# Router logits made inside the norm's block, rotary rows padded to 128 partitions, token rows in plain order

## The chip, the cores and the metric

The kernel runs on one core of one Trainium2 chip. The metric is the device time of one execution in microseconds (us), from the start of the program to its end. Lower is better.

## What is computed

Two layers on 512 latent tokens and 256 context tokens of width 1024. Layer 0 mixes tokens by retention, layer 1 by latent attention; a mixture of experts follows each. Cut to what the change touches:

```python
# ahead of every mixture of experts
h = modulate(rmsnorm(x, norm_ffn[i]), shift, scale)     # (N, 1024), N = 768, then 512
s = jax.nn.sigmoid((h @ router_w).astype(jnp.float32))  # (N, 64)
... top 8 of 64 experts per token, weights from s
gu = lax.ragged_dot(h[tok], w_gu, sizes)                # each expert reads the rows of its tokens
# attention of layer 1: 8 heads, 128 plain and 64 rotary columns for each query and key
s = jnp.einsum('bqhd,bkhd->bhqk', q, k)                 # (128 + 64) deep
p = jax.nn.softmax(s, axis=-1)
```

## The kernel before, in words

The program is a sequence of blocks; a block ends when all engines have ended in it. TensorE (PE) works on tiles of 128 tokens, 6 in layer 0 and 4 in layer 1. The blocks around the change are these.

- **`norm_modulate`** (L225), called by `expert_layer` (L1607). Per tile, VectorE (DVE) multiplies x by 1/rms and the scale into `scaled_x` (L316) and adds the shift (L321), which also permutes: it writes `h` column p*4+k of each half to place k*128+p, so a write of one float in every 512 bytes. SyncE (SP) stores `h` to DRAM (L271) as soon as it is ready, PE turns it in eight 128x128 transposes (L339), ScalarE (ACT) copies it from PSUM to `hT` (L289). `h` and `turned` have two buffers each. The router's weights are loaded in the same block (L267) and waited for by SP alone.
- **`route`** (L911). SP issues the load of the shared expert's weights `sh_gu` at the block's start (L999). PE first makes the logits of all tiles, eight matmuls each with 64 moving columns (L1031), ACT takes the sigmoid (L1078), and DVE picks experts from it (L1123 on). PE's order goes on: `gate_up(0)` and `gate_up(1)` of the shared expert (L1038, behind a wait for `sh_gu`), then the ranks (L1048, behind the mask from DVE), and the rest of DVE's picks waits for these ranks.
- **`experts`** (L1250) loops over blocks of 128 (token, expert) pairs. GpSimd (POOL) gathers rows of `h` from DRAM (L1331), PE turns them (L1375, eight transposes), ACT and DVE split the turned rows and the weights into high and low parts (L1430, L1488, L1434, L1492, L1441, L1496), and PE multiplies in three passes (L80 to L82). `prod` of a block comes from DVE (L1500), is turned by PE (L1392) and multiplied again. The weights of the next expert are loaded by SP into two raw buffers, each issue waiting until DVE has split the old content. Because `h` lies permuted in DRAM, each of the eight transposes reads 128 adjacent floats of a row.
- **`attention`** (L2002). For each head and each of four query tiles PE makes scores in two pieces of 512 and 256 keys: the plain part `qnT` by `knT` (L2137), then the rotary part `qrT` by `krT` over 64 partitions (L2138). DVE takes the maximum (L2266), ACT the exponent, DVE normalises, PE turns the probabilities (L2146). After four tiles PE multiplies by the values (L2155). In between PE turns the next head's rows (L2125 for `qn` and `qr`, L2128 for `kn`). The block starts with loads of constants, for which DVE waits before it stages head 0 (L2061).

In a transpose call the data is the stationary operand: for `qr`, 64 wide, the load of weights is shown as 128x64 and the matmul's moving side as 128x128. The lines that set the order:

```python
for kk in range(KD):                                                   # L1375, experts
    mm = pe.transpose(turn_ps[:, kk * P:(kk + 1) * P], rows[:, j, kk * P:(kk + 1) * P], ident[:])
...
with pe.Fori(0, last) as i:
    for j in range(2):
        turn_rows(i + 1, j)
        turn_prod(i, j)
        gate_up(i + j, 1 - j)
        down(i, j)
```

Of the kernel before, what the change touches and what calls it, by code (L numbers as in the profile page):

```python
# [22 lines left out]
P = 128  # L23
D = 1024
# [200 lines left out]
def norm_modulate(k, ident, layer, which, norm_w, mod_dram, tiles, x_sb, hT, hT_lo=None, x_dram=None, h_dram=None, prefetch=(), by_row=False):  # L225
# [6 lines left out]
    n = len(tiles)  # L232
    t0 = tiles[0]
    streams = sorted({int(t >= TC) for t in tiles})
    with ExitStack() as ctx:
# [9 lines left out]
        scaled_x = k.sb(ctx, "scaled_x", [P, D]) if by_row else None  # L245
        turned = k.ps(ctx, "turned", [P, 2, D])
        x_in, scale_in, shift_in = [k.sem("ctx_in"), k.sem("x_in")], k.sem("scale_in"), k.sem("shift_in")
        squares, ms_ready, root_ready, rinv_ready = k.sem("squares"), k.sem("ms_ready"), k.sem("root_ready"), k.sem("rinv_ready")
        scale_ready, scaled, h_ready = k.sem("scale_ready"), k.sem("scaled"), k.sem("h_ready")
        h_turned, hT_ready, lo_ready = k.sem("h_turned"), k.sem("hT_ready"), k.sem("lo_ready")  # L250
# [4 lines left out]
        def _(sp):  # L255
            if x_dram is not None:
                sp.dma_start(x_sb[:, 0:TC], x_dram[0].rearrange("b (t p) d -> p (b t) d", p=P)).then_inc(x_in[0], 16)
                sp.dma_start(x_sb[:, TC:T], x_dram[1].rearrange("b (t p) d -> p (b t) d", p=P)).then_inc(x_in[1], 16)
# [9 lines left out]
            if h_dram is not None:  # L268
                for i, t in enumerate(tiles):
                    sp.wait_ge(h_ready, i + 1)  # L270
                    sp.dma_start(h_dram[i * P:(i + 1) * P, :], h[:, i % 2]).then_inc(h_out[i % 2], 16)  # L271
                for j in range(2):
                    sp.wait_ge(h_out[j], 16 * (n // 2))
            if prefetch:
                sp.wait_ge(prefetched, 16 * len(prefetch))

        @block.scalar
        def _(act):
            for i, t in enumerate(tiles):
                if x_dram is not None and t in (0, TC):  # L280
                    act.wait_ge(x_in[t // TC], 16)
                if i:
                    act.wait_ge(squares, i)
                act.activation(square[:], x_sb[:, t], ACT.Square, accum_out=ms[:, t:t + 1]).then_inc(squares, 1)
            act.wait_ge(ms_ready, 1)
            act.activation(root[:, t0:T], mse[:, t0:T], ACT.Sqrt).then_inc(root_ready, 1)
            for i, t in enumerate(tiles):
                act.wait_ge(h_turned, i + 1)
                act.activation(hT[:, :, i * P:(i + 1) * P], turned[:, i % 2].rearrange("p (k m) -> p k m", k=KD),  # L289
                               ACT.Copy).then_inc(hT_ready, 1)  # L290

        @block.vector
        def _(dve):
            def split(i):
                dve.wait_ge(hT_ready, i + 1)
                at = slice(i * P, (i + 1) * P)
                dve.tensor_tensor(hT_lo[:, :, at], turned[:, i % 2].rearrange("p (k m) -> p k m", k=KD), hT[:, :, at].bitcast(F32),
                                  ALU.subtract).then_inc(lo_ready, 1)

# [9 lines left out]
            for i, t in enumerate(tiles):  # L309
                s = int(t >= TC)  # L310
                if i >= 2:
                    dve.wait_ge(h_turned, i - 1)
                    if h_dram is not None:
                        dve.wait_ge(h_out[i % 2], 16 * (i // 2))
                plain = scaled_x[:] if by_row else h[:, i % 2]
# [4 lines left out]
                if by_row:  # L320
                    dve.tensor_tensor(h[:, i % 2].rearrange("q (s k p) -> q s p k", s=2, p=P), plain.rearrange("q (s p k) -> q s p k", s=2, p=P),  # L321
                                      shift[:, s].rearrange("q (s p k) -> q s p k", s=2, p=P), ALU.add).then_inc(h_ready, 1)
                else:
                    dve.tensor_tensor(plain, plain, shift[:, s], ALU.add).then_inc(h_ready, 1)
                if by_row:
                    dve.wait_ge(h_ready, i + 1)
                if hT_lo is not None and i:
                    split(i - 1)
            if hT_lo is not None:
                split(n - 1)  # L330
# [580 lines left out]
def route(k, ident, layer, hT, x_sb, tiles, book, mod_dram, rw, bias, lower, stock):  # L911
# [18 lines left out]
    with ExitStack() as ctx:  # L930
# [22 lines left out]
        s = k.sb(ctx, "s", [P, n, E])  # L953
# [26 lines left out]
        logits = bank[:, 0, 0:n * E].rearrange("p (t e) -> p t e", t=n)  # L980
# [10 lines left out]
        made, logits_ready, s_ready, mask_ready, ranks_ready, slots_ready = (  # L991
            k.sem(x) for x in ("made", "logits_ready", "s_ready", "mask_ready", "ranks_ready", "slots_ready"))
# [4 lines left out]
        def _(sp):  # L997
            for s in range(2):
                sp.dma_start(w_gu[:, s * KD // 2:(s + 1) * KD // 2], a["sh_w_gu"][layer].rearrange("(s p k) n -> s p k n", s=2, p=P)[s]).then_inc(gu_in, 16)  # L999
            sp.dma_start(w_down[:], a["sh_w_down"][layer].rearrange("(k p) n -> p k n", p=P)).then_inc(down_in, 16)  # L1000
            for s in streams:
                sp.dma_start(gate[:, s], mod_dram[s, layer][5 * D:6 * D].partition_broadcast(P)).then_inc(gate_in, 16)
# [25 lines left out]
        def _(pe):  # L1028
            for t in range(n):
                for kk in range(KD):  # L1030
# [1368 lines left out]
```

## Time and profile before

| | us |
|---|---|
| median of 3 runs | 3421.33 |
| lowest and highest run | 3412.57, 3430.79 |
| the profiled execution, its own time | 3428.8 |
| span in its profile, first to last instruction | 3427.1 |
| PE busy | 2993.3 (87% of the span) |
| DVE busy | 2187.0 (64%) |
| ACT busy | 1639.2 (48%) |
| POOL busy | 889.6 (26%) |
| mean granted TensorE clock | 0.931 |

How to read it: a time of the profile counts from the first instruction of the span. Layer 0's `norm_modulate` and `route` lie at 1102 to 1241 us, its expert loop at 1242 to about 2040; attention at 2248 to 2505; layer 1's norm and route at 2565 to 2662 and its expert loop to about 3355. PE is TensorE's matmuls, PEld its loads of stationary operands, which overlap them. A granted clock of 0.50 is the lower of the two levels, 1.2 GHz; 1.00 is 2.4 GHz. A float32 matmul call may be shown as two instructions (x96 for 48 calls).

### The profile page before, as it was taken

Reading aid. Unit: us, or ns where it says so; the run is one execution under the profiler, and the core shown is the slowest. Engines: PE = TensorE matmul, PEld = TensorE weight load, DVE = VectorE, ACT = ScalarE, POOL = GpSimd, SP = SyncE. Lnnn points to the kernel's source line nnn. Section 1 sums busy time; section 2 is a strip of 40 time slices with the busy share of each in tenths; the row PEclk is TensorE's granted clock in tenths of the full one; section 3 lists DMA queues with packets and bytes.
Section 4 is the critical chain, followed back from the end, with each engine's and each line's share of the span. In section 5 each row is a group of like instructions: output and inputs, shape, how many; then the busy total and the mean of one; then the engine's idle time right before and its main releaser. Section 6 shows DMA issues by size and latency. Waiting matters only on the chain. (4 is left out here: it accounts for less than half of the span.)

```text
span 3427.1 us, 43820 instructions
## 1 busy us (share of the span) xinstructions
PE 2993.3 (87%) x14952; PEld 2290.1 (67%) x14952; DVE 2187.0 (64%) x2532; ACT 1639.2 (48%) x1917; POOL 889.6 (26%) x737
## 2 busy tenths in 40 slices
PE   6999999989978869999999956868878799999991
PEld 2986969869656548777777744324455587777771
DVE  3553644536332669888988867332236798888896
ACT  2222222222121238877878746123322688778881
POOL 0000000000000013566555530023200335666650
PEclk7999999999989789999999988879987899999996
DMA  5441522414051339999999966100023699999995
GB/s 180 133 124 53 152 80 89 129 47 143 25 203 59 116 143 377 388 368 381 390 383 382 387 255 242 52 5 0 0 72 148 252 388 354 366 375 371 353 349 234
DMA packets 200085, 732.49 MB, mean 214 GB/s; under 512 B 34700, under 2 KB 81078, under 8 KB 140838
## 3 DMA queue, kind: packets, MB, share of 16 engines
q1 hardware_dynamic: 142712, 633.64, 50.1%
q0 software_dynamic: 44016, 88.98, 6.8%
q10 hardware_dynamic: 13248, 8.39, 0.8%
q8 instruction: 72, 1.18, 0.1%
q14 instruction: 37, 0.30, 0.0%
HBM read 708.77 MB, written 89.21 MB: 233 GB/s over the span
## 5 line engine op out<-in xcount | busy, mean ns | idle before, releaser
L1488 DVE TENSOR_TENSOR gu_lo<-raw_gu,gu_hi 128x2048 fp32r<-128x2048 f32 x288 | 659.7, 2292 | 120.9 <-ACT gu_hi L1430 119.0
L1430 ACT ACTIVATE gu_hi<-raw_gu 128x2048 fp32r<-128x2048 f32 x288 | 551.6, 1917 | 236.9 <-DMA raw_gu<-in_exp_w_gu 214.9
L80 PE MATMUL bank<-gu_hi,xT_hi 128*128 128x512 f32 x1152 | 469.7, 408 | 6.6 <-DVE gu_lo L1488 6.5
L80 PE MATMUL bank<-w_hi,hT_hi 128*128 128x256 f32 x1536 | 444.5, 289 | 17.1 <-issue 9.8
L81 PE MATMUL bank<-gu_lo,xT_hi 128*128 128x512 f32 x1152 | 456.5, 396 | 0.0
L82 PE MATMUL bank<-gu_hi,xT_lo 128*128 128x512 f32 x1152 | 456.3, 396 | 0.0
L82 PE MATMUL bank<-w_hi,hT_lo 128*128 128x256 f32 x1536 | 438.3, 285 | 0.0
L81 PE MATMUL bank<-w_lo,hT_hi 128*128 128x256 f32 x1536 | 435.8, 284 | 0.0
L1331 POOL DMA_INDIRECT rows<-h,from_row x144 | 334.3, 2322 | 122.8 <-POOL from_row L1328 121.9
L1492 DVE TENSOR_TENSOR down_lo<-raw_down,down_hi 128x2048 fp32r<-128x2048 f32 x144 | 330.2, 2293 | 37.0 <-ACT down_hi L1434 24.2
L1343 POOL DMA_INDIRECT y<-y,to_row x144 | 192.1, 1334 | 553.7 <-ACT y L1454 530.1
L80 PEld LDWEIGHTS bank<-w_hi,hT_hi 128*128 128x128 f32 x1536 | 294.0, 191 | 35.4 <-issue 27.8
L81 PEld LDWEIGHTS bank<-w_lo,hT_hi 128*128 128x128 f32 x1536 | 295.9, 193 | 0.0
L82 PEld LDWEIGHTS bank<-w_hi,hT_lo 128*128 128x128 f32 x1536 | 292.4, 190 | 0.0
L1434 ACT ACTIVATE down_hi<-raw_down 128x2048 fp32r<-128x2048 f32 x144 | 277.2, 1925 | 1.8 <-DMA raw_down<-in_exp_w_down 1.7
L80 PEld LDWEIGHTS bank<-gu_hi,xT_hi 128*128 128x128 f32 x1152 | 217.5, 189 | 57.0 <-DVE gu_lo L1488 10.5
L82 PEld LDWEIGHTS bank<-gu_hi,xT_lo 128*128 128x128 f32 x1152 | 217.1, 188 | 53.0
L81 PEld LDWEIGHTS bank<-gu_lo,xT_hi 128*128 128x128 f32 x1152 | 217.9, 189 | 45.5
L80 PE MATMUL bank<-down_hi,prodT_hi 128*128 128x512 f32 x576 | 227.6, 395 | 3.3 <-DVE prodT_lo L1505 3.3
L82 PE MATMUL bank<-down_hi,prodT_lo 128*128 128x512 f32 x576 | 227.6, 395 | 0.0
L81 PE MATMUL bank<-down_lo,prodT_hi 128*128 128x512 f32 x576 | 227.4, 395 | 0.0
L1339 POOL COPY to_row<-row_of 128x1 uint32 (+1 forms) x144 | 213.8, 1485 | 0.1
(331 smaller groups left out, 4840.2 us busy)
## 6 DMA issues: line engine op xcount, KB each, us to landing
raw_gu<-in_exp_w_gu SPq DMA_DIRECT2D x288, 1024.0 KB, 15.4
raw_down<-in_exp_w_down SPq DMA_DIRECT2D x144, 1024.0 KB, 15.0
ada<-in_ada_w SPq DMA_DIRECT2D x80, 512.0 KB, 3.7
picked<-y SPq DMA_DIRECT2D x20, 2048.0 KB, 14.2
w<-in_ret_w_in SPq DMA_DIRECT2D x32, 1024.0 KB, 5.9
ada<-in_ada_w SPq DMA_DIRECT2D x4, 2048.0 KB, 18.1
raw_wo<-in_ret_w_o SPq DMA_DIRECT2D x8, 1024.0 KB, 5.0
oT<-oT ACTq DMA_DIRECT2D x24, 256.0 KB, 2.6
```

The costliest lines, as they stand in the source:

```text
L80: pe.matmul(out, hi, w_hi, start=first, stop=False)
L81: pe.matmul(out, hi, w_lo, start=False, stop=False)
L82: return pe.matmul(out, lo, w_hi, start=False, stop=final)
L1331: pool.indirect_dma_start(rows[:, j], None, h_dram, bass.IndirectOffsetOnAxis(ap=from_row[:, j:j + 1], axis=0), bounds_check=h_dram.shape[ ...
L1339: pool.tensor_copy(to_row[:, j:j + 1], row_of[:, 1, bass.ds(b, 1)]).then_inc(to_ready, 1)
L1343: pool.indirect_dma_start(y_dram, bass.IndirectOffsetOnAxis(ap=to_row[:, j:j + 1], axis=0), y[:, j], None, bounds_check=book.picks - 1, oo ...
L1430: act.activation(gu_hi[:, j, s * HK:(s + 1) * HK], raw_gu[:, j, s], ACT.Copy).then_inc(gu_hi_ready[s], 1)
L1434: act.activation(down_hi[:, j], raw_down[:, j], ACT.Copy).then_inc(down_hi_ready, 1)
L1488: dve.tensor_tensor(gu_lo[:, j, at], raw_gu[:, j, s], gu_hi[:, j, at].bitcast(F32), ALU.subtract).then_inc(gu_ready[s], 1)
L1492: dve.tensor_tensor(down_lo[:, j], raw_down[:, j], down_hi[:, j].bitcast(F32), ALU.subtract).then_inc(down_ready, 1)
```

## The change

- `norm_modulate` makes the logits: after the transposes of tile i, PE makes the logits of tile i-1 into a PSUM tile of the norm's block, the last tile's after all transposes. The first of them waits for the router's weights. ACT takes the sigmoid at the block's end into `score`, a tile that `route` receives. `route` has no logits and no sigmoid.
- `h` isn't permuted: the shift is added in place, in plain order, and `scaled_x` is gone. The transposes of `norm_modulate` and of `experts` read every fourth float of a half row (`by_rows`), a step of 16 bytes, so that `hT` and `turn_ps` hold what they held.
- `krT` and `qrT` have 128 partitions. DVE sets the upper 64 of both to zero at the start of `attention`, PE waits for it before the first scores, and the rotary matmul runs over 128 partitions.

```diff
+HK = KD // 2
+def by_rows(x):
+    return x.rearrange("q (s p k) -> q s k p", s=2, p=P)
+
-def norm_modulate(k, ident, layer, which, norm_w, mod_dram, tiles, x_sb, hT, hT_lo=None, x_dram=None, h_dram=None, prefetch=(), by_row=False):
+def norm_modulate(k, ident, layer, norm_w, mod_dram, tiles, x_sb, hT, h_dram, rw, score, prefetch):
...
-        scaled_x = k.sb(ctx, "scaled_x", [P, D]) if by_row else None
         turned = k.ps(ctx, "turned", [P, 2, D])
+        logits = k.ps(ctx, "logits", [P, n, E])
...
         @block.scalar
...
                 act.activation(hT[:, :, i * P:(i + 1) * P], turned[:, i % 2].rearrange("p (k m) -> p k m", k=KD),
                                ACT.Copy).then_inc(hT_ready, 1)
+            act.wait_ge(logits_ready, n)
+            act.activation(score[:], logits[:], ACT.Sigmoid)
...
                 if i >= 2:
                     dve.wait_ge(h_turned, i - 1)
-                    if h_dram is not None:
-                        dve.wait_ge(h_out[i % 2], 16 * (i // 2))
-                plain = scaled_x[:] if by_row else h[:, i % 2]
+                    dve.wait_ge(h_out[i % 2], 16 * (i // 2))
+                plain = h[:, i % 2]
                 dve.scalar_tensor_tensor(plain, x_sb[:, t], rinv[:, t:t + 1], scale[:, s], ALU.mult, ALU.mult).then_inc(scaled, 1)
...
-                if by_row:
-                    dve.tensor_tensor(h[:, i % 2].rearrange("q (s k p) -> q s p k", s=2, p=P), plain.rearrange("q (s p k) -> q s p k", s=2, p=P),
-                                      shift[:, s].rearrange("q (s p k) -> q s p k", s=2, p=P), ALU.add).then_inc(h_ready, 1)
...
+                dve.tensor_tensor(plain, plain, shift[:, s], ALU.add).then_inc(h_ready, 1)
...
         @block.tensor
         def _(pe):
-            for i in range(n):
+            def turn(i):
                 pe.wait_ge(h_ready, i + 1)
                 if i >= 2:
-                    pe.wait_ge(hT_ready if hT_lo is None else lo_ready, i - 1)
+                    pe.wait_ge(hT_ready, i - 1)
                 for kk in range(KD):
-                    mm = pe.transpose(turned[:, i % 2, kk * P:(kk + 1) * P], h[:, i % 2, kk * P:(kk + 1) * P], ident[:])
+                    mm = pe.transpose(turned[:, i % 2, kk * P:(kk + 1) * P], by_rows(h[:, i % 2])[:, kk // HK, kk % HK], ident[:])
                 mm.then_inc(h_turned, 1)
+
+            def score_tile(i):
+                if i == 0:
+                    pe.wait_ge(prefetched, 16 * len(prefetch))
+                pe.wait_ge(hT_ready, i + 1)
+                for kk in range(KD):
+                    mm = pe.matmul(logits[:, i], hT[:, kk, i * P:(i + 1) * P], rw[:, kk, :], start=(kk == 0), stop=(kk == KD - 1))
+                mm.then_inc(logits_ready, 1)
+
+            for i in range(n):
+                turn(i)
+                if i:
+                    score_tile(i - 1)
+            score_tile(n - 1)

-def route(k, ident, layer, hT, x_sb, tiles, book, mod_dram, rw, bias, lower, stock):
+def route(k, ident, layer, hT, x_sb, tiles, book, mod_dram, s, bias, lower, stock):
...
         @block.tensor
         def _(pe):
-            for t in range(n):
-                for kk in range(KD):
-                    mm = pe.matmul(logits[:, t], hT[:, kk, t * P:(t + 1) * P], rw[:, kk, :], start=(kk == 0), stop=(kk == KD - 1))
-            mm.then_inc(logits_ready, 1)
-
...
         @block.scalar
         def _(act):
-            act.wait_ge(logits_ready, 1)
-            act.activation(s[:], logits, ACT.Sigmoid).then_inc(s_ready, 1)
-
...
-            dve.wait_ge(s_ready, 1)
             then(dve.tensor_tensor(sel[:], s[:], bc(bias[:], [P, n, E], [1]), ALU.add))
...
                 for kk in range(KD):
-                    mm = pe.transpose(turn_ps[:, kk * P:(kk + 1) * P], rows[:, j, kk * P:(kk + 1) * P], ident[:])
+                    mm = pe.transpose(turn_ps[:, kk * P:(kk + 1) * P], by_rows(rows[:, j])[:, kk // HK, kk % HK], ident[:])
                 mm.then_inc(turned, 1)
...
-        qnT, qrT = k.sb(ctx, "qnT", [P, 2, SEQ]), k.sb(ctx, "qrT", [ROPE, 2, SEQ])
+        qnT, qrT = k.sb(ctx, "qnT", [P, 2, SEQ]), k.sb(ctx, "qrT", [P, 2, SEQ])
...
-                    mm = pe.matmul(score_ps[t % 2][:, lo:hi], qrT[:, j, t * P:(t + 1) * P], krT[0:ROPE, lo:hi], start=False, stop=True)
+                    mm = pe.matmul(score_ps[t % 2][:, lo:hi], qrT[:, j, t * P:(t + 1) * P], krT[:, lo:hi], start=False, stop=True)
...
+            pe.wait_ge(padded, 2)
             scores(0, 0, 0)
...
+            dve.memset(krT[ROPE:P], 0.0).then_inc(padded, 1)
+            dve.memset(qrT[ROPE:P], 0.0).then_inc(padded, 1)
             dve.wait_ge(rows_in, 80)
...
-            krT = k.sb(heads, "krT", [ROPE, T * P])
+            krT = k.sb(heads, "krT", [P, T * P])
```

## Rows read from the trace of the kernel before

**Rows 1.** Stretches: us, busy PE, PEld, DVE, ACT, POOL, PEclk, DMA share, GB/s.

```profile
1137.00:1157.00 20.00, 20.00 (x96) 20.00 (x95) 0.00 (x0) 0.93 (x1) 1.55 (x8) 0.50 0.56 211
...
1300.00:1400.00 100.00, 100.00 (x489) 82.09 (x488) 91.82 (x65) 84.91 (x75) 38.10 (x42) 1.00 1.00 393
```

**Rows 2.** Timeline of PE in the two expert loops: start us, us, instructions, idle before.

```profile
1282.29 1.04 PE L1375 MATMUL bank<-ident,rows 128*128 128x128 f32 x8
...
1405.70 1.03 PE L1375 MATMUL bank<-ident,rows 128*128 128x128 f32 x8
...
1508.31 0.44 PE L1392 MATMUL bank<-ident,prod 128*128 128x128 f32 x2 [0.48 <-DVE prod L1500]
...
1999.05 1.03 PE L1375 MATMUL bank<-ident,rows 128*128 128x128 f32 x8
...
2702.53 1.03 PE L1375 MATMUL bank<-ident,rows 128*128 128x128 f32 x8
...
3336.38 1.03 PE L1375 MATMUL bank<-ident,rows 128*128 128x128 f32 x8
```

**Rows 3.** Groups by line over 1250 to 3345: busy us, mean ns, idle before, releasers.

```profile
L1430 ACT ACTIVATE gu_hi<-raw_gu 128x2048 fp32r<-128x2048 f32 x286 | 547.9, 1917 | 225.9 <-DMA raw_gu<-in_exp_w_gu 214.9 <-PEq L930 10.7
...
L80 PEld LDWEIGHTS bank<-gu_hi,xT_hi 128*128 128x128 f32 x1144 | 216.0, 189 | 56.6 <-DVE gu_lo L1488 10.5
...
L1375 PEld LDWEIGHTS bank<-ident,rows 128*128 128x128 f32 x1152 | 137.3, 143 | 64.4 <-DMA rows<-h,from_row 37.1 <-issue 8.1
```

**Rows 4.** Groups by line of DVE, 1100 to 1240: strided and adjacent operands.

```profile
L321 DVE TENSOR_TENSOR h<-scaled_x,shift 128x1024 f32<-128x1024 f32 x6 | 11.6, 1939 | 0.2
L316 DVE SCALAR_TENSOR_TENSOR scaled_x<-x,rinv,scale 128x1024 f32<-128x1024 f32 x6 | 7.7, 1286 | 0.2
L1220 DVE TENSOR_TENSOR x<-x,gated 128x1024 f32<-128x1024 f32 x6 | 7.3, 1225 | 0.2
...
L1128 DVE TENSOR_TENSOR gs<-best 128x48 f32<-128x48 f32 x1 | 0.2, 244 | 0.0
...
L1172 DVE TENSOR_TENSOR start<-end,nblk 128x64 f32<-128x64 f32 x1 | 0.2, 225 | 0.0
```

**Rows 5.** Timeline of norm and route, layer 0; last, DMA issues, KB, median us.

```profile
1116.85 1.97 PE L339 MATMUL turned<-ident,h 128*128 128x128 f32 x8 [16.09 <-DVE h L321]
...
1136.68 20.71 PE L1031 MATMUL bank<-router_w,hT 128*128 128x64 f32 x96 [1.37 <-PEq L235]
...
1157.18 15.55 PE L1038 MATMUL bank<-sh_gu,hT 128*128 128x512 f32 x32
...
1172.57 0.19 PE L1048 MATMUL bank<-mask_bf,before 128*128 128x64 bf16 x1
...
1173.36 7.11 PE L1038 MATMUL bank<-sh_gu,hT 128*128 128x512 f32 x16
...
h<-h SPq DMA_DIRECT2D x6, 512.0 KB, 2.6
sh_gu<-in_sh_w_gu SPq DMA_DIRECT2D x2, 1024.0 KB, 5.8
```

**Rows 6.** Timeline of PE in attention: one tile's scores and the next instruction.

```profile
2370.54 1.02 PE L2137 MATMUL bank<-knT,qnT 128*128 128x512 f32 x2
2371.49 1.12 PE L2138 MATMUL bank<-krT,qrT 64*128 64x512 f32 x2
2372.54 0.70 PE L2137 MATMUL bank<-knT,qnT 128*128 128x256 f32 x2
2373.17 0.70 PE L2138 MATMUL bank<-krT,qrT 64*128 64x256 f32 x2
2373.80 0.44 PE L2128 MATMUL bank<-ident,kn 128*128 128x128 f32 x2
```

**Rows 7.** DVE's first work in attention (timeline), and the memset in the expert blocks (lines).

```profile
2253.70 0.96 DVE L2061 TENSOR_TENSOR kn<-kv,rk 128x768 f32<-128x768 f32 x1 [5.63 <-DMA sin<-const_mla_sin]
...
L1347 POOL MEMSET rows<- 128x2048 f32 x2 | 3.6, 1805 | 176.3 <-issue 176.3
```

More of the change, by code:

```diff
@@ L221, in _ @@
             split(T - 1)
-def norm_modulate(k, ident, layer, which, norm_w, mod_dram, tiles, x_sb, hT, hT_lo=None, x_dram=None, h_dram=None, prefetch=(), by_row=False):
+HK = KD // 2
+def by_rows(x):
+    return x.rearrange("q (s p k) -> q s k p", s=2, p=P)
+def norm_modulate(k, ident, layer, norm_w, mod_dram, tiles, x_sb, hT, h_dram, rw, score, prefetch):
     nc = k.nc
     n = len(tiles)
+    which = 3
     t0 = tiles[0]
@@ L267, in _ @@
                 sp.dma_start(dst, src).then_inc(prefetched, 16)
-            if h_dram is not None:
[L269 to L275, printed above, removed]
+            for i, t in enumerate(tiles):
+                sp.wait_ge(h_ready, i + 1)
+                sp.dma_start(h_dram[i * P:(i + 1) * P, :], h[:, i % 2]).then_inc(h_out[i % 2], 16)
+            for j in range(2):
+                sp.wait_ge(h_out[j], 16 * (n // 2))
+            sp.wait_ge(prefetched, 16 * len(prefetch))
         @block.scalar
@@ L279, in _ @@
             for i, t in enumerate(tiles):
-                if x_dram is not None and t in (0, TC):
-                    act.wait_ge(x_in[t // TC], 16)
                 if i:
@@ L319, in _ @@
                     dve.wait_ge(shift_in, 16 * len(streams))
-                if by_row:
-                    dve.tensor_tensor(h[:, i % 2].rearrange("q (s k p) -> q s p k", s=2, p=P), plain.rearrange("q (s p k) -> q s p k", s=2, p=P),
-                                      shift[:, s].rearrange("q (s p k) -> q s p k", s=2, p=P), ALU.add).then_inc(h_ready, 1)
[L323 to L330, printed above, removed]
+                dve.tensor_tensor(plain, plain, shift[:, s], ALU.add).then_inc(h_ready, 1)
         @block.tensor
         def _(pe):
-            for i in range(n):
+            def turn(i):
                 pe.wait_ge(h_ready, i + 1)
                 if i >= 2:
-                    pe.wait_ge(hT_ready if hT_lo is None else lo_ready, i - 1)
+                    pe.wait_ge(hT_ready, i - 1)
                 for kk in range(KD):
-                    mm = pe.transpose(turned[:, i % 2, kk * P:(kk + 1) * P], h[:, i % 2, kk * P:(kk + 1) * P], ident[:])
+                    mm = pe.transpose(turned[:, i % 2, kk * P:(kk + 1) * P], by_rows(h[:, i % 2])[:, kk // HK, kk % HK], ident[:])
                 mm.then_inc(h_turned, 1)
+            def score_tile(i):
[10 more added lines that the diff above has]
+            score_tile(n - 1)
 def reached(s, i):
@@ L952, in route @@
         unused = k.sb(ctx, "unused", [P, NB])
-        s = k.sb(ctx, "s", [P, n, E])
         sel = k.sb(ctx, "sel", [P, n, E])
@@ L979, in route @@
         bank = k.ps(ctx, "bank", [P, 8, NC])
-        logits = bank[:, 0, 0:n * E].rearrange("p (t e) -> p t e", t=n)
         counts = bank[:, 0, n * E:(n + 1) * E]
@@ L990, in route @@
         numbered, at_block_ready, at_place_ready, distance_ready, table_done, expert_out = k.sem("numbered"), k.sem("at_block_ready"), k.sem("at_place_ready"), k.sem("distance_ready"), k.sem("table_done"), k.sem("expert_out")
-        made, logits_ready, s_ready, mask_ready, ranks_ready, slots_ready = (
-            k.sem(x) for x in ("made", "logits_ready", "s_ready", "mask_ready", "ranks_ready", "slots_ready"))
+        made, mask_ready, ranks_ready, slots_ready = (
+            k.sem(x) for x in ("made", "mask_ready", "ranks_ready", "slots_ready"))
         step, expert_ready = k.sem("step"), k.sem("expert_ready")
@@ L997, in _ @@
         def _(sp):
-            for s in range(2):
-                sp.dma_start(w_gu[:, s * KD // 2:(s + 1) * KD // 2], a["sh_w_gu"][layer].rearrange("(s p k) n -> s p k n", s=2, p=P)[s]).then_inc(gu_in, 16)
+            for half in range(2):
+                sp.dma_start(w_gu[:, half * KD // 2:(half + 1) * KD // 2], a["sh_w_gu"][layer].rearrange("(s p k) n -> s p k n", s=2, p=P)[half]).then_inc(gu_in, 16)
             sp.dma_start(w_down[:], a["sh_w_down"][layer].rearrange("(k p) n -> p k n", p=P)).then_inc(down_in, 16)
-            for s in streams:
-                sp.dma_start(gate[:, s], mod_dram[s, layer][5 * D:6 * D].partition_broadcast(P)).then_inc(gate_in, 16)
+            for stream in streams:
+                sp.dma_start(gate[:, stream], mod_dram[stream, layer][5 * D:6 * D].partition_broadcast(P)).then_inc(gate_in, 16)
             sp.wait_ge(expert_ready, 1)
@@ L1616, in expert_layer @@
             bias = k.sb(normed, "router_bias", [P, E])
+            score = k.sb(normed, "score", [P, n, E])
             lower = k.sb(normed, "lower", [P, NG, NG])
@@ L1621, in expert_layer @@
                      (lower[:], k.c["lower"].rearrange("p (g f) -> p g f", g=NG)))
-            norm_modulate(k, ident, layer, 3, k.a["norm_ffn"][layer], mod_dram, tiles, x_sb=x_sb, hT=hT, h_dram=h_dram, prefetch=loads, by_row=True)
-            route(k, ident, layer, hT, x_sb, tiles, book, mod_dram, rw, bias, lower, stock)
+            norm_modulate(k, ident, layer, k.a["norm_ffn"][layer], mod_dram, tiles, x_sb, hT, h_dram, rw, score, loads)
+            route(k, ident, layer, hT, x_sb, tiles, book, mod_dram, score, bias, lower, stock)
         experts(k, ident, layer, book, h_dram, y_dram, stock)
@@ L2027, in attention @@
         rows_in = k.sem("rows_in")
-        passed = k.sem("passed")
+        passed, padded = k.sem("passed"), k.sem("padded")
         step, staged, head_turned, head_out = k.sem("step"), k.sem("staged"), k.sem("head_turned"), k.sem("head_out")
@@ L2205, in copy_head @@
                 else:
-                    act.activation(qrT[:, j], head_ps[0:ROPE], ACT.Copy, scale=float(QK) ** -0.5).then_inc(head_out, 1)
+                    act.activation(qrT[0:ROPE, j], head_ps[0:ROPE], ACT.Copy, scale=float(QK) ** -0.5).then_inc(head_out, 1)
             def exps(i, j, t):
```

13 lines of the change are left out of this document (2 added, 11 removed).

## The prediction

> **What bounds the kernel now.** I read the busy shares by stretch first. In the logits stretch PE is busy all the time, at a granted clock of 0.50, and DVE does nothing; early in the expert loop PE is busy 100% at clock 1.00 and the DMA share is 1.00 as well [rows 1]. So two stretches must be told apart in the expert loops, and I took the timeline of PE there. From 1282.29 to 1405.70 us 13 blocks pass, 9.49 us each, without a wait: PE is the bound. Over the whole loop of layer 0, to 1999.05, there are 72 blocks in 716.8 us, 9.96 us each; in layer 1 64 blocks from 2702.53 to 3336.38, 9.90 us each [rows 2]. What PE waits for in the later blocks is `prod` from DVE, 0.48 us in the block shown [rows 2], and the groups by line say where that comes from: ACT waited 214.9 us for raw weights [rows 3]. So a later block is bound by transfers, with PE only 0.4 to 0.5 us behind. Last came the timelines of the norm, the route and attention, which the change edits.
>
> **The norm and the route.** Per tile DVE takes 1.29 us for the scaling and 1.94 us for the permuting add [rows 4], 3.3 us with the hand-over, and PE's eight transposes lie beside it: 1.97 us from first start to last end, some 0.21 us from start to start [rows 5]. An add of the same shape on adjacent floats takes 1.23 us [rows 4], so DVE drops to 2.6 us a tile. Ahead of tile i it also waits for the store of tile i-2, as it did; a store lands 2.6 us after its issue [rows 5] and now has the 2.6 us of one tile for it, so this wait costs 0.1 to 0.3 us a tile, beside PE. But PE now has 1.7 us of transposes and one tile's logits, (1157.18 - 1136.68) / 6 = 3.42 us [rows 5], together 5.1 us. PE becomes the bound of the norm's block. What follows is counted from the moment when `h` of the second tile is ready, itself 1.4 us earlier (two adds at 0.7).
>
> Before, with n tiles: n-2 DVE periods of 3.3, last turn, copy and block end 3.5, n times 3.42 of logits, then `gate_up(0)`. That is 37.2 us for n = 6 and 23.8 for n = 4. After: 1.7, n-2 times 5.12, two tiles of logits 6.8, and 0.9 for sigmoid and block end: route starts 29.9 or 19.5 us later. Here the cover that hid a transfer is gone. SP issues `sh_gu` at the route's start, and its two parts land 5.8 us after issue by the median [rows 5], and the second comes behind the first; I take 7 us for both. Before, 20.5 us of logits covered that. Now `gate_up(0)`, which stands ahead of the ranks in PE's order, waits for it: 36.9 and 26.5 us, less the 1.4. So layer 0 gains 1.7 us and layer 1 loses 1.3. DVE's path to the mask (12 us) stays beside the two `gate_up` calls: from `gate_up(0)` to the ranks 15.4 us pass [rows 5], begun at the low clock, and now begun behind an idle PE. I add 1.4 us for a later rise in two layers: +1 in all. The table load of the sigmoid goes behind the last copy, beside PE's last logits: nothing, and 1.3 us on the path if it isn't there. The wait for the router's weights costs nothing, since they are issued over 10 us ahead of the first logits; POOL's queue has no part in this.
>
> **The rotary rows.** One tile's scores go 2370.54, 2371.49, 2372.54, 2373.17, 2373.80: 0.95, 1.05, 0.63 and 0.63 us between starts, 3.26 in all [rows 6]. In an unbroken stream of 128 rows, 16 instructions of 512 columns take 7.11 us up to the last one's end, 0.43 from start to start [rows 5]; 256 columns take half. That would be 0.86, 0.86, 0.43 and 0.43, sum 2.58. The excess sits wherever the array goes from 128 to 64 rows or back, about 0.2 us each time. With 128 rows everywhere 0.68 us a tile should go, and 32 tiles make 21.8 us. All of PE's scores are on the path, since it waits only at fixed chains behind them. Some of DVE's normalised probabilities will now come later than PE asks for them; I allow 1.5 us for that. I take -20. Bounds: 0 if the excess has another cause, -30 if the five tiles that ran at half clock also run at the full one. The two memsets have 1792 floats a partition, at POOL's 1.8 us for 2048 [rows 7] under 1.6 us, inside DVE's 5.63 us wait for constants [rows 7]: nothing; uncovered it would be 1.6.
>
> **The strided loads.** No row shows PE with such a load. Each of the 1152 expert transposes now loads its stationary operand with one float from every 16 bytes. Below, 0: the load takes 143 ns and a transpose goes every 0.108 us with the load beside the matmul [rows 2, 3]. A gain has no mechanism: nothing of the transpose is removed. A load of an fp32r operand takes 189 ns [rows 3]; I read the 46 ns more as a second pass over 128 columns, so one pass streams in about 0.05 us and can double before it fills the 0.108. The nearest rows for the stride are DVE's. A write of one float in 512 bytes adds (1939 - 1225) / 1024 = 0.70 ns a float; a read of one float in 32 bytes takes 244 ns for 48 floats where 64 adjacent ones take 225 [rows 4], at least the same. Adjacent floats take DVE about 1.04 ns, so a strided one takes 1.74, a factor of 1.7. I can carry over the factor or the time. The factor makes PE's pass 0.09 us, hidden: 0. The time makes it 1.74 x 128 = 0.223 us, not hidden. I take the factor, since PE's rate for adjacent floats already is not DVE's. Above all that, if the load (0.14 + 0.17) stood in front of each matmul unhidden, a block would be 2.5 us longer, 12.0 us: 72 x 12.0 - 717 + 64 x 12.0 - 634 = +281. The norm's ten tiles run at the low clock, where a transpose takes 0.21 anyway: under 0.2 us a tile.
>
> **The sum.** +1 - 20 + 0 = -19. The profiled execution took 3428.8 us, so 3410 against it; it lies 7.5 us above the median of 3421.3, and against that it is 3402.
>
> **Rivals.** (1) *The strided load sets PE's pace in the expert loops*: slower. A transpose would come every 0.223 us, eight of them 0.93 us more, and a block of PE alone 10.42 us. Transfers give 9.96 and 9.90 us now, so from that point PE decides: 72 x 10.42 - 716.8 = +33.5, 64 x 10.42 - 633.9 = +33.0, first and last blocks +4. With the rest, 3402 + 70 = 3472. It decides from a spacing of 0.16 us on; at that it costs little. For it: 46 ns for 128 floats is 1.4 ns for four adjacent ones, near DVE's 1.74 for one strided float, so both may meet one limit per 16-byte piece. Against it: the load lies beside a matmul and has room. The Trainium skill, "Advanced Engine Details and Errata", section SBUF Cachelines, speaks against this change: reading another 16-byte line at each access pays a penalty, and it takes two hits in a line to hide it. By that rule this rival is what happens. DVE's rows agree with it [rows 4], and no row has PE reading that way. (2) *The clock rises in the norm*: with PE denser, logits at 0.11 us a step would take 1.7 us a tile, DVE bounds again at 2.7, and the two layers win about 16 and 8 us: 3378. Against it: 20 us of logits without a gap stayed at 0.50 [rows 1]. (3) *The padding removes nothing*: 3422. Against it: the excess appears at every change of rows and nowhere else. (4) *The load is never hidden*: 3402 + 281 = 3683.
>
> **How the numbers follow.** Chances: forecast 0.54, (1) 0.33, (2) 0.05, (3) 0.04, (4) 0.04. A measurement here can tell about 0.5%, 17 us. The forecast is 19 us, on the edge, with its own range 3388 to 3416 (the terms' small errors, and the clock in attention, which some heads start at half rate): 0.32 of its 0.54 is faster, 0.22 the same. Faster: 0.32 + 0.05 = 0.37. Same: 0.22 + 0.04 = 0.26. Slower: (1) and (4), 0.37. The range goes from 3386 to 3480, which leaves out (2), (4) and a small upper end of (1).
>
> **What would show it.** In the changed profile: PEld of L1375's successor at 143 ns or near 190, and eight transposes to the next L1392 in 0.87 us, mean 9.96 and 9.90 us a block (0.31 and 1.8 us if (1) holds, every block near 10.4 and no wait for `prod`). Scores of a tile 2.6 us. PE at clock 0.50 through the norm with 5.1 us a tile; `gate_up(0)` after a wait for `sh_gu` of 6 to 7 us; ranks 1 to 2 us earlier in layer 0 and later in layer 1. I am wrong if L1375's loads grow beyond 0.2 us, or if scores still take 3.3 us.

## The result and the profile after

The changed kernel takes 3375.18 us (median of 4 runs, 3372.49 to 3381.6) where the kernel before takes 3426.01 (4 runs, 3412.57 to 3430.79): ratio 0.9863, 95% interval 0.9844 to 0.9882. It is faster by 50.8 us, and lies 11 us below the forecast range. These four runs of the kernel before spread over 18 us; in the 9 to 23 runs of it made beside each experiment below the median was 3421.4 to 3421.7 us, and against that the gain is 46 us. The ratio's interval allows 40 to 53 us. The profiled run took 3377.3 us, its span is 3375.5 (before 3427.1). By stages of the two spans:

| stage | before | after | difference | forecast |
|---|---|---|---|---|
| start to first scaling of layer 0's norm (not edited) | 1113.56 | 1111.41 | -2.2 | |
| layer 0, first scaling to ranks | 59.01 | 48.02 | -11.0 | -1.0 |
| expert loop 0, 72 blocks | 9.955 each | 9.918 | -2.7 | 0 |
| attention, first transpose to last values | 241.10 | 207.55 | -33.6 | -20 |
| layer 1, first scaling to ranks | 46.57 | 45.67 | -0.9 | +2.0 |
| expert loop 1, 64 blocks | 9.904 each | 9.894 | -0.6 | 0 |

(The forecast's +1 for the two layers contains 1.4 us for a later clock rise, split evenly here. The loops are taken from their third block to the last, a mean per block.) The rows add up to -51.0 of -51.6; the rest lies in stretches that the change doesn't touch.

**The norm of layer 0**, from the timeline after; it answers to [rows 5]. Columns as there.

```profile
1111.41 1.28 DVE L312 SCALAR_TENSOR_TENSOR h<-x,rinv,scale 128x1024 f32<-128x1024 f32 x1
...
1113.87 1.28 DVE L312 SCALAR_TENSOR_TENSOR h<-x,rinv,scale 128x1024 f32<-128x1024 f32 x1
...
1116.46 1.98 PE L325 MATMUL turned<-ident,h 128*128 128x128 f32 x8 [0.48 <-DVE h L316]
1116.69 1.28 DVE L312 SCALAR_TENSOR_TENSOR h<-x,rinv,scale 128x1024 f32<-128x1024 f32 x1 [0.28 <-DMA h<-h]
...
1118.24 3.52 PE L333 MATMUL logits<-router_w,hT 128*128 128x64 f32 x16
...
1121.55 1.91 PE L325 MATMUL turned<-ident,h 128*128 128x128 f32 x8
1123.25 1.93 PE L333 MATMUL logits<-router_w,hT 128*128 128x64 f32 x16
...
1125.02 1.16 PE L325 MATMUL turned<-ident,h 128*128 128x128 f32 x8
1126.02 1.90 PE L333 MATMUL logits<-router_w,hT 128*128 128x64 f32 x16
...
1131.49 3.68 PE L333 MATMUL logits<-router_w,hT 128*128 128x64 f32 x32
...
1135.95 0.81 SPq L997 DMA_DIRECT2D sh_gu<-in_sh_w_gu  x2
...
1135.99 0.56 DVE L1112 TENSOR_TENSOR sel<-score,router_bias 128x384 f32<-128x384 f32 x1 [7.22 <-PEq L243]
...
1144.04 15.55 PE L1031 MATMUL bank<-sh_gu,hT 128*128 128x512 f32 x32 [8.87 <-DMA sh_gu<-in_sh_w_gu]
...
1159.43 0.19 PE L1041 MATMUL bank<-mask_bf,before 128*128 128x64 bf16 x1
```

Read down PE's starts. DVE needs 2.46 us a tile (1111.41 to 1113.87), and the store wait is 0.28 us, as forecast. The first full round of PE, 1116.46 to 1121.55, takes 5.09 us, as forecast too. The next takes 3.47 (to 1125.02) and the ones behind it 2.73: a tile's logits fall from 3.52 to 1.93 us and the transposes from 1.98 to 1.16. `sel` comes 24.6 us behind the first scaling (44.4 before). Then PE waits for `sh_gu`, issued at 1135.95, until 1144.04. The stretches show the clock.

```profile
1115.00:1123.20 8.20, 7.72 (x37) 7.32 (x36) 6.30 (x6) 2.05 (x2) 0.00 (x0) 0.50 0.52 215
1123.20:1136.00 12.80, 11.97 (x106) 11.83 (x104) 5.03 (x5) 5.92 (x7) 0.05 (x1) 1.00 0.26 102
1137.00:1144.00 7.00, 0.00 (x0) 0.00 (x0) 6.72 (x53) 0.24 (x1) 0.93 (x4) 0.50 0.94 377
```

They answer to the logits stretch of [rows 1] (us, busy time of PE, PEld, DVE, ACT and POOL, granted clock, DMA share, GB/s): half clock, then full, then half again with PE idle. In layer 1 the clock rises only inside the last two tiles' logits, and `gate_up(0)` waits there too (the last line shows 14 of the 32 instructions, which take 16.91 us together):

```profile
2528.93 3.52 PE L333 MATMUL logits<-router_w,hT 128*128 128x64 f32 x16
...
2533.94 3.51 PE L333 MATMUL logits<-router_w,hT 128*128 128x64 f32 x16
...
2538.96 4.11 PE L333 MATMUL logits<-router_w,hT 128*128 128x64 f32 x32
2551.02 9.18 PE L1031 MATMUL bank<-sh_gu,hT 128*128 128x512 f32 x14 [7.95 <-DMA sh_gu<-in_sh_w_gu]
```

**Attention**, PE's timeline after, beside [rows 6]: one tile's scores and the next instruction.

```profile
2258.10 1.02 PE L2127 MATMUL bank<-knT,qnT 128*128 128x512 f32 x2
2258.96 1.02 PE L2128 MATMUL bank<-krT,qrT 128*128 128x512 f32 x2
2259.82 0.59 PE L2127 MATMUL bank<-knT,qnT 128*128 128x256 f32 x2
2260.25 0.59 PE L2128 MATMUL bank<-krT,qrT 128*128 128x256 f32 x2
2260.68 0.60 PE L2118 MATMUL bank<-ident,kn 128*128 128x128 f32 x4
```

The steps are 0.86, 0.86, 0.43 and 0.43 us, 2.58 in all, as worked out from the unbroken stream. But 32 tiles' scores went from 114.9 to 84.9 us, 29.9 less and not 21.8: five tiles ran at half clock before (6.30, 4.41, 6.19, 4.96 and 4.57 us), and only the first does now (4.16). Those five carried 26.4 - 5 x 3.26 = 10.1 us of half clock; the one left carries 1.6.

**The expert loops**, groups by line after (1250 to 3345), beside [rows 3]:

```profile
L1419 ACT ACTIVATE gu_hi<-raw_gu 128x2048 fp32r<-128x2048 f32 x286 | 547.5, 1915 | 203.5 <-DMA raw_gu<-in_exp_w_gu 192.6 <-PEq L930 10.7
...
L1364 PEld LDWEIGHTS bank<-ident,rows 128*128 128x128 f32 x1136 | 160.0, 208 | 36.8 <-DMA rows<-h,from_row 18.1 <-issue 7.2
...
L80 PEld LDWEIGHTS bank<-gu_hi,xT_hi 128*128 128x128 f32 x1150 | 216.6, 188 | 55.3 <-DVE gu_lo L1477 8.9
```

A load with one float in 16 bytes takes 208 ns (143 before, adjacent floats). The timeline shows what it costs PE:

```profile
1269.16 1.12 PE L1364 MATMUL bank<-ident,rows 128*128 128x128 f32 x8
1270.11 0.38 PE L1381 MATMUL bank<-ident,prod 128*128 128x128 f32 x2
```

Eight transposes take 0.95 us up to the next instruction, 0.87 before. A block in which PE waits for nothing takes 9.58 us (9.49 before), and more blocks run at that pace, 54 for 42. The mean of a loop did not grow for it: ACT's wait for raw weights, 192.6 us (214.9 before), is still where the mean pace comes from.

### The profile page after: what moved, and what is told of

It is laid out like the page before. It is cut to its first block and busy times, and to the rows that moved or that the text cites. A ratio compares the mean times of both kernels' runs of the same rounds, so it can differ in the third digit from the quotient of the medians.

```text
span 3375.5 us, 43822 instructions
## 1 busy us (share of the span) xinstructions
PE 2941.8 (87%) x14952; PEld 2301.1 (68%) x14952; DVE 2180.0 (65%) x2534; ACT 1642.7 (49%) x1917; POOL 874.1 (26%) x737
## 5 line engine op out<-in xcount | busy, mean ns | idle before, releaser
L1419 ACT ACTIVATE gu_hi<-raw_gu 128x2048 fp32r<-128x2048 f32 x288 | 551.2, 1915 | 214.6 <-DMA raw_gu<-in_exp_w_gu 192.6
L1320 POOL DMA_INDIRECT rows<-h,from_row x144 | 320.3, 2224 | 122.7 <-POOL from_row L1317 121.0
L80 PEld LDWEIGHTS bank<-w_hi,hT_hi 128*128 128x128 f32 x1536 | 292.7, 191 | 35.9 <-issue 28.3
```

The source lines that it names most:

```text
L80: pe.matmul(out, hi, w_hi, start=first, stop=False)
L1320: pool.indirect_dma_start(rows[:, j], None, h_dram, bass.IndirectOffsetOnAxis(ap=from_row[:, j:j + 1], axis=0), bounds_check=h_dram.shape[ ...
L1419: act.activation(gu_hi[:, j, s * HK:(s + 1) * HK], raw_gu[:, j, s], ACT.Copy).then_inc(gu_hi_ready[s], 1)
```

## The experiments

All kernels below were timed beside the kernel before, whose median was 3421.4 to 3421.7 us each time; differences are against that. The changed kernel was not timed beside them: where one of them is compared with it, its 3375.2 us comes from the first comparison, and a few us of such a difference can be the spread.

**The padding alone.** The kernel before with `krT` and `qrT` of 128 rows and the two memsets.

```diff
-krT = k.sb(heads, "krT", [ROPE, T * P])
+krT = k.sb(heads, "krT", [P, T * P])
...
-mm = pe.matmul(..., qrT[:, j, t * P:(t + 1) * P], krT[0:ROPE, lo:hi], ...)
+mm = pe.matmul(..., qrT[:, j, t * P:(t + 1) * P], krT[:, lo:hi], ...)
```

> The kernel before with the rotary rows padded to 128 and nothing else. Theory (the 64-row matmuls cost twice: 0.17 us at each change of rows, and a clock that falls to half in attention): attention from its first transpose to the last head's values shrinks by 31 to 35 us as in the changed kernel, no tile's scores at half clock behind the first, run 31 to 35 us shorter (ratio 0.990 to 0.991). Rival (the changes of rows alone; the half-clock tiles were luck): 20 to 24 us (ratio 0.993 to 0.994), and some tiles' scores of 4 us or more stay.

3385.8 us, ratio 0.9903 (0.9887 to 0.992): -35.9, at the upper end of the theory's 31 to 35. Attention takes 207.55 us, to the digit that of the changed kernel, its scores 84.9, and again only the first tile is at half clock. In 207 us of attention the granted clock (third number from the end) and PE's busy time (first number after the length) are, before and with the padding:

```profile
2268.00:2475.00 207.00, 180.44 (x576) 83.77 (x576) 58.36 (x116) 66.41 (x123) 63.24 (x67) 0.88 0.00 0
```

```profile
2263.00:2470.00 207.00, 168.97 (x645) 99.82 (x643) 63.14 (x128) 73.04 (x134) 62.97 (x66) 0.95 0.01 4
```

The second stretch leaves out the first 5 us of attention and runs 5 us past its end; over the whole of attention the clock is 0.87 before and 0.94 with the padding.

**The logits alone.** The kernel before with the logits between the transposes and the sigmoid at the block's end; DVE's add still permutes, the rows stay at 64.

```diff
 for i in range(n):
     turn(i)
+    if i:
+        score_tile(i - 1)
+score_tile(n - 1)
```

> The kernel before with the logits and the sigmoid in the norm's block and nothing else; the add still permutes, so DVE needs 3.3 us a tile. Theory (putting logits between transposes is what lets the clock rise in layer 0's norm): the granted clock reaches 1.00 before the norm of layer 0 ends, its ranks come 8 to 11 us earlier against the norm's start, layer 1 within 2 us, run 8 to 13 us shorter. Rival (it rose because a faster DVE packed PE's work closer): clock 0.50 through both norms, layer 0 gains 1 to 2 us, layer 1 loses 1 to 2, run unchanged within 3 us.

3411.1 us, 0.9976 (0.9963 to 0.9989): -10.5. First scaling to ranks takes 51.7 and 43.7 us (-7.3 and -2.9), so layer 0 wins a little less and layer 1 a little more than the theory had. The clock rises in both layers; in layer 0, PE's timeline:

```profile
1122.59 3.51 PE L336 MATMUL logits<-router_w,hT 128*128 128x64 f32 x16
...
1127.60 3.51 PE L336 MATMUL logits<-router_w,hT 128*128 128x64 f32 x16
...
1132.62 2.15 PE L336 MATMUL logits<-router_w,hT 128*128 128x64 f32 x16
...
1135.48 1.90 PE L336 MATMUL logits<-router_w,hT 128*128 128x64 f32 x16
```

So the mixed order is enough for the rise, one tile later than in the changed kernel.

**The plain order alone.** The kernel before with `h` in plain order and `by_rows` in both places that turn it.

```diff
-mm = pe.transpose(..., rows[:, j, kk * P:(kk + 1) * P], ident[:])
+mm = pe.transpose(..., by_rows(rows[:, j])[:, kk // HK, kk % HK], ident[:])
```

> The kernel before with token rows in plain order and strided transposes and nothing else. Theory (a strided load costs 0.01 us of spacing, hidden in most blocks): loads near 208 ns, a block of PE alone 9.57 us instead of 9.49, expert loops within 4 us of the kernel before, norms 0.7 us a tile shorter (10 tiles, 7 us), run 3 to 7 us shorter. Rival (1) of the prediction is already out at 10.4 us a block; the other rival now is that the expert loops pay 50 blocks x 0.085 us = 4 us and more, run 0 to 3 us shorter.

3416.9 us, 0.9987 (0.9976 to 0.9998): -4.8. First scaling to ranks: 55.0 and 43.5 us, -4.0 and -3.1, which is DVE's 0.7 us a tile for six and four tiles. The load takes 208 ns, a block of PE alone 9.58 us for 9.49, and the loops' means are 9.87 and 9.95 us (9.96 and 9.90 before): no cost that can be told. The three parts give -35.9 - 10.5 - 4.8 = -51.2 us. The whole change gave -50.8 against its own four runs of the kernel before and -46 against the median that the parts are measured by, so the parts add up within some 5 us.

**Two changes of rows in a tile.** The kernel before, with all plain products of a tile ahead of its rotary ones.

```diff
 for lo, hi in ((0, NC), (NC, NK)):
     pe.matmul(score_ps[t % 2][:, lo:hi], qnT[...], knT[:, j, lo:hi], start=True, stop=False)
+for lo, hi in ((0, NC), (NC, NK)):
     mm = pe.matmul(score_ps[t % 2][:, lo:hi], qrT[...], krT[0:ROPE, lo:hi], start=False, stop=True)
```

> The kernel before, rotary rows still 64, but a tile's four matmul calls ordered plain 512, plain 256, rotary 512, rotary 256, so that the array changes rows twice a tile and not four times. Theory (the cost sits at the changes): scores of a tile at full clock 2.9 us instead of 3.26, 32 tiles 11 us, run 9 to 14 us shorter, and half-clock tiles remain since 64-row matmuls remain. Rival (the cost sits in the 64-row matmuls themselves, wherever they stand): scores stay 3.2 to 3.3 us and the run within 2 us.

3400.3 us, 0.9943 (0.9927 to 0.996): -21, more than the theory's 9 to 14.

```profile
2464.22 1.46 PE L2137 MATMUL bank<-knT,qnT 128*128 128x512 f32 x4
2465.61 1.55 PE L2139 MATMUL bank<-krT,qrT 64*128 64x512 f32 x4
2467.09 0.88 PE L2147 MATMUL bank<-ident,probs 128*128 128x128 f32 x6
```

A tile takes 1.39 + 1.48 = 2.87 us at full clock: of the 0.68 us of excess 0.29 is left, with half the changes. It is paid at a change, 0.15 to 0.17 us each; the amount of 64-row work is the same. In the profiled run attention is 226.5 us (-14.6), with three tiles above 4 us (5.71, 4.17, 4.62) in place of five: 32 x 0.39 = 12.5 for the changes, 2 us for the rest. Of the other 6 us I know only that the profiled run was the slowest of its kernel at 3409.

**All logits behind all transposes.** The changed kernel with its norm's loop parted in two.

```diff
 for i in range(n):
     turn(i)
-    if i:
-        score_tile(i - 1)
-score_tile(n - 1)
+for i in range(n):
+    score_tile(i)
```

> The changed kernel with PE's order in the norm's block altered: all tiles' transposes first, then all tiles' logits, sigmoid still at the block's end. Theory (logits between transposes let the clock rise; logits alone do not, as in the 20 us of the kernel before): every logits instruction at half clock, 3.4 us a tile; from the first scaling to the ranks 61 us in layer 0 (48.0 in the changed kernel) and 48 to 49 in layer 1 (45.7), run 15 to 17 us longer than the changed kernel's 3375. Rival (the clock rises in this block for another reason, such as the time since PE last rested): logits reach 0.11 us a step within the block, layer 0 at 48 to 52 us, run within 5 us of 3375.

3398.7 us, 0.9921 (0.9897 to 0.9945): 23.5 us above the changed kernel. The end of the norm in layer 0:

```profile
1128.32 1.23 PE L325 MATMUL turned<-ident,h 128*128 128x128 f32 x8 [0.88 <-DVE h L316]
1130.77 1.98 PE L325 MATMUL turned<-ident,h 128*128 128x128 f32 x8 [1.22 <-DVE h L316]
1132.54 20.58 PE L333 MATMUL logits<-router_w,hT 128*128 128x64 f32 x96
```

The same matmuls with the same operands in one stream stay at 3.43 us a tile, half clock, for 20.6 us. Before them the clock had been full for one tile's transposes (1.23 us). First scaling to ranks: 63.8 and 49.9 us, +15.8 and +4.2 against the changed kernel, of its +23.5, where 15 to 17 were expected; its four runs lie 19 us apart (3384.1 to 3403.3). This kernel shows what the forecast had in mind: its reading of [rows 1] was right of a stream of logits, and the stream isn't what the change runs.

**The shared weights loaded in the norm.** The changed kernel with `sh_gu` issued by SP behind the router's weights, ahead of the stores of `h`.

```diff
 for dst, src in prefetch:
     sp.dma_start(dst, src).then_inc(prefetched, 16)
+for dst, src in gu_loads:
+    sp.dma_start(dst, src).then_inc(gu_in, 16)
```

> The changed kernel with the load of sh_gu issued by SP in the norm's block, behind the router's weights, into a tile that both blocks share. Theory (route now waits for this load, 8.1 and 7.2 us at its start, and for nothing else there): gate_up(0) starts with the route and at full clock, from the route's start to the ranks 14 us instead of 23.5 and 24.0, run 15 to 20 us shorter than the changed kernel, 3355 to 3361. Rival (the path through the mask or a delayed store of h takes the load's place): 23.5 goes to 17 us or more, run within 10 us of 3375.

3358.6 us, 0.9819 (0.9803 to 0.9834): 16.6 us below the changed kernel. `gate_up(0)` starts with the route; first scaling to ranks 45.0 and 35.8 us (48.0 and 45.7). In layer 0 the norm itself grew from 24.6 to 29.5 us: DVE waits 2.6 us for a store of `h`, which now stands behind 2 MB of weights, and the clock rises two tiles later, inside the fourth tile's logits, 15 us behind the first ones.

**All scores over 64 rows.** The kernel before with the plain product over 64 partitions only; it leaves out the other half of the plain depth.

```diff
-pe.matmul(..., qnT[:, j, t * P:(t + 1) * P], knT[:, j, lo:hi], ...)
+pe.matmul(..., qnT[0:ROPE, j, t * P:(t + 1) * P], knT[0:ROPE, j, lo:hi], ...)
```

> The kernel before with the plain part of the scores over 64 partitions too, so that the second half of its depth is left out and the four calls of a tile have 64 rows alike. Theory (the cost at full clock is at the changes of rows): inside a tile's scores the steps are 0.86 and 0.43 us but for the first, a tile 2.6 to 2.8 us at full clock. For the clock two ideas are told apart. If matmuls of 64 rows let it fall, half-clock scores become more than the five tiles of before and attention takes over 225 us. If it fell because PE waited at the changes, attention takes 207 to 215 us and the half-clock tiles are gone, as with the padding.

3397.8 us, but not to be compared as a whole: other numbers in attention send the tokens of layer 1 to other experts, and its loop has 62 blocks between the same marks in place of 64, some 19.6 us. Attention alone takes 244.6 us, 3.4 more than before, with an array that changes rows only on entry and exit:

```profile
2365.99 1.12 PE L2137 MATMUL bank<-knT,qnT 64*128 64x512 f32 x2
2366.95 1.02 PE L2138 MATMUL bank<-krT,qrT 64*128 64x512 f32 x2
2367.81 0.59 PE L2137 MATMUL bank<-knT,qnT 64*128 64x256 f32 x2
2368.24 0.59 PE L2138 MATMUL bank<-krT,qrT 64*128 64x256 f32 x2
2368.76 0.44 PE L2128 MATMUL bank<-ident,kn 128*128 128x128 f32 x2
```

The steps are 0.96, 0.86, 0.43 and 0.52: no excess inside, 0.10 and 0.09 us at the ends. But 8 of the 32 tiles take 4.6 to 5.4 us. Tiles slowed by the clock, by kernel: 8 with all scores on 64 rows, 3 in the one of two changes, 1 with none on 64 rows (five kernels). The attention of before has 5 in its own profile and 4, 4, 4 and 3 in the four kernels that keep it (the logits alone, the plain order alone, the last kernel below and the next one), so a difference of one or two tiles means nothing. The order 8, 3 to 5, 1 fits the theory that work over 64 rows goes with a lower clock. Since the kernels differ in idle time as well, it isn't separated from that.

**Other strides.** The kernel before, its expert transposes gathering other columns: every second float in even blocks (8 bytes apart), every eighth in odd ones (32 bytes). It leaves out the right pairing of the rows with their weights, so its numbers, and in layer 1 its choice of experts, are others.

```diff
+if j == 0:
+    mm = pe.transpose(..., rows[:, j].rearrange("q (s p k) -> q s k p", s=4, p=P)[:, kk // 2, kk % 2], ident[:])
+else:
+    mm = pe.transpose(..., rows[:, j].rearrange("q (p k) -> q k p", p=P)[:, kk], ident[:])
```

> The kernel before with other columns gathered by the expert transposes, so that the rows no longer meet their weights: even blocks read every second float (8 bytes), odd ones every eighth (32 bytes). Adjacent floats gave 143 ns for a load, every fourth (16 bytes) 208 ns. Theory (the price is per 16-byte piece touched): 8 bytes stays near 143 to 165 ns and eight transposes take 0.87 us, 32 bytes is at 208 ns like 16 bytes and 0.95 us. Rival (the price grows with the step): 8 bytes near 165 ns, 32 bytes at 300 ns or more, and odd blocks of PE alone take over 10 us.

```profile
L1376 PEld LDWEIGHTS bank<-ident,rows 128*128 128x128 f32 x568 | 80.0, 206 | 42.9 <-DMA rows<-h,from_row 37.3
...
L1378 PEld LDWEIGHTS bank<-ident,rows 128*128 128x128 f32 x568 | 75.4, 193 | 16.0 <-issue 10.0
```

206 ns at 8 bytes, 193 at 32, 208 at 16: neither theory holds. Eight transposes take 0.95 us at 8 bytes and 0.89 at 32. Whatever is paid is paid by any load that isn't adjacent, and doesn't grow with the step. The kernel's 3403.7 us (one run) is again short of two blocks in layer 1, and isn't compared.

**The shared weights behind the stores.** As the kernel that loads them in the norm, but issued behind the last store of `h`.

```diff
 for i, t in enumerate(tiles):
     sp.wait_ge(h_ready, i + 1)
     sp.dma_start(h_dram[i * P:(i + 1) * P, :], h[:, i % 2]).then_inc(h_out[i % 2], 16)
+for dst, src in gu_loads:
+    sp.dma_start(dst, src).then_inc(gu_in, 16)
```

> The changed kernel with sh_gu loaded behind the last store of h in the norm's block, so that the stores are not delayed as in e6 (first scaling to gate_up(0) 29.5 us in layer 0 there, 24.6 us in the changed kernel up to the route's start). Theory: what e6 left is the late stores and the clock that rose later for them. Then the store wait on DVE is back at 0.3 us, layer 0 reaches gate_up(0) 25 to 27 us behind the first scaling and the ranks 40 to 42 us, layer 1 as in e6 (35.8 us to the ranks), 3 to 5 us below e6's 3358.6: 3353 to 3357 us. Rival: the second half of sh_gu now lands behind the route's start, gate_up(0) waits 1 to 3 us, and the time is e6's or up to 3 us above it.

```profile
1124.77 1.27 SPq L277 DMA_DIRECT2D sh_gu<-in_sh_w_gu  x2
...
1133.73 15.70 PE L1030 MATMUL bank<-sh_gu,hT 128*128 128x512 f32 x32 [2.95 <-DMA sh_gu<-in_sh_w_gu]
...
1149.27 0.19 PE L1040 MATMUL bank<-mask_bf,before 128*128 128x64 bf16 x1
```

3355.1 us, 0.9812 (0.9794 to 0.983): the fastest here, 20 us below the changed kernel, 3.5 below the earlier issue, which the intervals don't separate. First scaling to `gate_up(0)` and to the ranks in layer 0: 25.3 and 40.9 us, in layer 1 35.7 to the ranks, as the theory had it; the wait that the rival named is there as well, 2.95 us of idle PE, 2.1 of them behind the route's start. The clock rose earlier here than in the changed kernel, inside the first tile's logits (2.80 us, from 1115.26), with the same order of PE's work up to there.

**The change without the padding.** The changed kernel with its rotary rows at 64 again: the first experiment's diff, undone.

> The changed kernel with its rotary rows back at 64: everything else of the change. Theory (the parts add up, each in its own stage): the padding alone gave 35.9 us, so the time is 3375.2 + 36 = 3411 us within 4 us, attention takes 241 us again with its half-clock tiles, first scaling to ranks 48.0 and 45.7 us as in the changed kernel. Rival (the parts work through one another, for example by the clock or by what transfers meet): 3400 us or below, or above 3417.

3407.0 us, 0.9957 (0.9944 to 0.9971): 31.8 above the changed kernel, at the theory's lower edge. Attention takes 238.1 us and four tiles are at half clock again (6.31, 4.62, 4.96 and 4.56 us), where the changed kernel has one; first scaling to ranks 48.4 and 46.1 us. The parts add up from this side as well: 32 to 36 us of the change's 46 to 51 are the padding.

## Why the prediction was wrong

Point by point, by its own steps.

- **The bound of the expert loops** was read rightly: transfers, with PE close behind, and the loops kept their pace.
- **DVE's tile** (2.6 us; 2.46), the store wait (0.1 to 0.3; 0.28), PE as the next bound with 5.1 us a tile (5.09) and the hidden table load (1132.73, beside PE's last logits) are as forecast. So is the lost cover of `sh_gu`, within a us: 7 us forecast; PE waited 8.0 us behind the route's start in layer 0 (1135.99 to 1144.04) and 7.2 in layer 1. The removal of this wait gave 16.6 to 20 us, more than the 15.2 of the two waits: in layer 1 `gate_up(0)`, now begun without the pause, takes 13.8 us to the ranks and not 16.8.
- **"PE becomes the bound of the norm's block"** failed in what it was built on, 3.42 us a tile to the end. This is the first failed step. The low clock of [rows 1] was the clock of a stream of logits alone. Mixed with transposes the same logits had the full clock from the second tile on in layer 0. That is rival (2)'s condition, given 0.05 because "20 us of logits without a gap stayed at 0.50". They did so again where the order was put back, and that says nothing of the mixed order. That rival (2)'s 3378 us lies near the measured 3375 is luck: it asked 16 and 8 us of the two layers, which won 11.0 and 0.9, and attention gave the rest. The route starts 19.8 and 9.2 us sooner behind the first scaling, and `sh_gu` takes back 8.0 and 7.2, so that the two layers win 11.0 and 0.9 where +1 for both was forecast. The Trainium skill, "TensorE: Matmul & The Clock Gate", Part 4: PE-mode transpose, says that the full clock doesn't engage for transposes. By that rule the mixed order would have stayed low as well, and the forecast would have stood. The trace doesn't agree: eight transposes took 1.16 us behind the rise (1.98 before it), and a run of transposes with gaps had the full clock for a tile (1.23 us) when logits alone had not.
- **The 1.4 us for a later rise** behind an idle PE isn't there in layer 0: `gate_up(0)` to ranks 15.4 us again; in layer 1 16.8 for 16.4.
- **The rotary rows** had the right mechanism, and the tile is 2.58 us as worked out. The term was mis-sized: -20 against -33.6. The changes of rows gave 21.4 us (114.86 - 10.13 less 84.94 - 1.58), the clock 8.5 in the scores, and 3.6 lie in the rest of attention; the 1.5 us for DVE's probabilities did not appear (PE waits 2.5 us for them, 2.3 before), but PE's waits for ACT's copies of the turned probabilities grew from 15.0 to 18.1 us. The text had the bound of -30 with the five half-clock tiles, and then gave the forecast a range down to 3388 only, which takes just 14 us for everything. The bound was stated and not used, and the measured term lies beyond it.
- **The strided loads** at 0 are right for the time. The factor was right as well, about: 143 to 208 ns is 1.45, and the spacing went from 0.109 to 0.119 us, not 0.223. Yet the test "if L1375's loads grow beyond 0.2 us" was a bad one: they did, without effect. What decides is the spacing, and it would have had to reach 0.16. In 136 blocks at 0.08 us PE has 11 us more to do. The blocks at PE's own pace do take 0.09 us longer each, and the transfers, which set the mean, take it up; by this estimate a kernel bound by PE throughout would pay the 11 us. Of rival (1) the penalty was there, and small. The rule behind it, in the Trainium skill's "Advanced Engine Details and Errata", section SBUF Cachelines, agrees with the trace in that adjacent floats are cheaper (143 ns), and not in that two hits on a line are enough: at 8 bytes a load took 206 ns.
- **The sum**: +1 - 20 + 0 = -19 against -50.8, or -51.6 between the two profiled spans. Of that miss of 32.6 us 12.9 lie in the norm and the route, where the clock was forecast too low, 13.6 are attention's size, 2.2 drift ahead of the change and 3.3 the expert loops; of these two no run shows a cause.

What stays open: when in a norm's block the clock rises (with the same order of work, from the first tile's logits to the fourth's); why it falls for some tiles of attention and not for others, and how much of its 8.5 us is due to rows and how much to the denser work.

## What to carry to other kernels

A granted clock read in a stretch belongs to the order of work in it; where a change mixes that work with other work, price the stretch at both levels and let the range reach both. Before a stage is shortened, list the loads that it covers and issue them a stage earlier; here that was worth another 17 to 20 us. Ahead of the stores that someone waits for they delayed one by 2.6 us, behind them they didn't, though the two whole times aren't told apart. And a bound that is written down for a term has to be in the range.

## What the runs showed of the hardware

- 96 matmuls of 64 columns in a row stayed at the half clock for 20.6 us; with eight transposes between each 16 the clock was full 5 us behind the first logits in the changed kernel (1118.24 to 1123.25), and some 10 in the one with the logits alone (1122.59 to 1132.62). With the shared weights loaded in the norm the same order took 15 us when they went ahead of the stores (1115.80 to 1130.99) and under 3 behind them.
- A change between 128 and 64 rows of the array costs 0.15 to 0.17 us inside the scores at full clock, and 0.09 to 0.10 where transposes stand on the other side.
- An fp32 load of a transpose's stationary operand takes 143 ns from adjacent floats and 193 to 208 ns from floats 8, 16 or 32 bytes apart, without order in the step; transposes fed so come every 0.112 to 0.119 us for 0.109.
